# Transposing attention probabilities by row halves of the array, ahead of the step's scores

## The chip, the cores and the metric

The kernel runs on one core of one Trainium2 chip. The metric is the device time of one execution in microseconds (us). Engines are named as the profile names them: PE is TensorE's matrix multiply, PEld its weight load, DVE is VectorE, ACT is ScalarE, POOL is GpSimd, SP is SyncE, which issues the loads and stores.

## What is computed

One layer of an encoder, for a prompt of 512 tokens and a sample of 256 tokens, model width 1024, with the same weights. All data is fp32.

```
h = x @ w_in                                   # 1024 -> 3328 columns: q,k,v,gate of two mixers
A (8 heads): rotary q,k; three dilated windows, joined by their softmax denominators
B (8 query heads, 2 kv heads): RMS-norm of q,k per head, axial rotary, dense attention
per head:  s = q k^T / 8 (+ log of the number of windows that hold the pair, for A)
           p = exp(s - max) / sum ;  o = p v ;  out = o * silu(gate)
y = LayerNorm(2^0.25 * x + concat(out_A, out_B) @ w_out)
```

## The kernel before

Precision. Each fp32 operand is held as a rounded high part and a low part (value minus high part), and a product is made of two or three matmuls of these parts. Making a high part is a copy on ACT, making a low part a subtraction on DVE or POOL.

Stages. First the input is transposed and a few chunks of the input projection run alone. From 97 us to about 400 us attention runs in *steps*, and the remaining projection work is spread among them as filling. Then the output projection and the LayerNorm follow.

Attention. The 16 heads are taken in 8 pairs. A pair has 5 units (`UNITS`): four blocks of 128 prompt queries against 512 keys, and the sample's two blocks of 128 queries against 256 keys, taken as one unit. That makes 40 steps, `w = 5 * pair + k`; k = 4 is the sample's. `v = 2 * w + s` numbers the unit of head s of the pair. In a step, for each head s:

- `scores(w)` (L584): six matmuls (twelve for k = 4), of 64 rows each. The two heads lie on the two 64-row halves of the array. They write `s_ps[s]`.
- `mask_max` (L916, DVE): adds the mask, takes the row maximum and writes `prob`.
- `exps` (L756, ACT): exponentials in place, with row sums.
- `invert` (L944, DVE): reciprocal of the sums. `scale` (L1147, POOL): multiplies `prob` by it.
- One step later (`LAG` = 1): `prob_transposes` (L602, PE) turns the four 128x128 blocks of a head's `prob` into `pt_ps[s]`, `prob_high` (L765, ACT) copies them to `p_hi`, `prob_low` (L932, DVE) writes `p_lo`.
- `values(G, s, step)` (L609): o = p v for one head and two query blocks (or for the sample). It runs in the steps whose number ends the pair's block 1, block 3 or the sample, plus one. Then `copy_low` (ACT) and `mix` (DVE).

Orders. Each engine executes its own list in order, with semaphores between them. In step w of the loops:

- PE: `scores(w)`; `prob_transposes` of step w-1, head 0 then head 1; `t_batch` (transposes of the next pair's queries and keys, in steps k = 0, 2 and, from pair 3 on for mixer A, 3); the projection items due by `BESIDE`; `values` if due.
- ACT, for s = 0, 1: `prob_high` of step w-1, then `exps` of step w. Then `t_high`, the weights' high parts, the evacuations, `copy_low`.
- DVE: both `mask_max` of step w; then for s = 0, 1 `prob_low` of step w-1 and `invert` of step w. Then `t_low`, the projection's work (rotary products, gates, norms), `mix`.
- POOL: both `scale` of step w, then low parts of weights and rotary sums.

Waits. `scores(w)` waits for both maxima of step w-1. `prob_transposes(v)` waits for the scaling of v. `values` waits for the low parts, and for head 1 also for the `t_low` of its step (L622). `mask_max` waits for the transposes of the unit that used the `prob` buffer before, four units back.

In the text a step begins with the first weight load that PE issues for it: before the change that is the load of `scores(w)`, after it the load of the transposes.

Of the kernel before, what the change touches and what calls it, by code (L numbers as in the profile page):

```python
# [24 lines left out]
F32 = mybir.dt.float32  # L25
F32R = mybir.dt.float32r
# [119 lines left out]
def build(nc, x_prompt, x_sample, w_in, w_out, q_norm, k_norm, ln_g, ln_b, consts, y_prompt, y_sample):  # L146
    ctx = ExitStack()
    with ctx:
# [19 lines left out]
        k_hi = sb("k_hi", [P, 2, TOK], F32R)  # L168
        k_lo = sb("k_lo", [P, 2, TOK], F32R)
        v_st = sb("v_st", [P, 2, TILES, 2 * HEAD_DIM], F32R)  # L170
        p_hi = sb("p_hi", [P, 2, 2, SEQ], F32R)
        p_lo = sb("p_lo", [P, 2, 2, SEQ], F32R)
        h_a = sb("h_a", [P, TILES, D_MODEL])
        h_va = sb("h_va", [P, TILES, WIDTH_A])
        queries_b_at = place[0]
# [238 lines left out]
        def unit(v):  # L414

            w, s = divmod(v, 2)
            return *divmod(w, UNITS), s
# [85 lines left out]
        def _(pe):  # L503
# [95 lines left out]
                            if r == 2 and n == len(blocks) - 1:  # L599
                                ins.then_inc(s_ready, 1)  # L600

            def prob_transposes(v):  # L602
                pe.wait_ge(scaled, v + 1)
                if v >= 2:
                    pe.wait_ge(pt_lo_done, v - 1)
                transpose_batch(pt_ps[v % 2], [prob[:, v % PRING, n * P:(n + 1) * P] for n in range(4)]) \
                    .then_inc(pt_ready, 1)

            def values(G, s, step):  # L609


                p, k = divmod(G, GROUPS)
                kv = head_columns(2 * p + s)[3]
                if k == 0:
                    pe.wait_ge(v_split, kv + 1)
                if G:
                    pe.wait_ge(mixed, G)
                w = UNITS * p + min(2 * k + 1, QT)
                sample = k == GROUPS - 1
                pe.wait_ge(pt_lo_done, 2 * w + s + 1)  # L620
                if s:
                    pe.wait_ge(t_lo_done, batches_through(step))  # L622
                base, keys = (QT, ST) if sample else (0, QT)
                o = o_ps[s][:, 0:2 * P].rearrange("p (t q) -> p t q", t=2)
                for n in range(keys):
                    if sample:
                        hi, lo = (a[:, s, 0, :].rearrange("p (t n q) -> p t n q", n=ST, q=P)[:, :, n, :]
                                  for a in (p_hi, p_lo))
                    else:
                        hi, lo = (a[:, s, :, n * P:(n + 1) * P] for a in (p_hi, p_lo))  # L630
                    v = values_of(kv)[:, base + n, :]
                    passes = [(o, v, hi), (o[0:HEAD_DIM], v[:, 0:HEAD_DIM], lo)]
                    last = n == keys - 1
                    for out, lhs, rhs in passes[::-1] if last else passes:
                        ins = nc.tensor.matmul(out, lhs, rhs, start=(n == 0 and rhs is hi), stop=(last and rhs is hi))  # L635
                ins.then_inc(pv_done, 1)
# [12 lines left out]
            for b, item in zip(first, first_items):  # L649
                t_batch(b)  # L650
                project(*item)
            for w in range(STEPS):
                if w < NW:
                    scores(w)
                if LAG <= w < NW + LAG:
                    for s in range(2):
                        prob_transposes(2 * (w - LAG) + s)
                for b in steps[w]:
                    t_batch(b, w)
                for m, tiles in WIDE_AT.get(w, ()):  # L660
                    wide_tile(m, tiles)
                for item in items_at(w):
                    project(*item)
                for G in groups_at(w):
                    for s in range(2):
                        values(G, s, w)
# [30 lines left out]
        def _(act):  # L697
# [64 lines left out]
                                               accum_out=den[:, s, t:t + 1])  # L762
                ins.then_inc(exp_done, 1)

            def prob_high(v):  # L765
                act.wait_ge(pt_ready, v + 1)
                p, k, s = unit(v)
                if k % 2 == 0 and v >= 2:
                    act.wait_ge(pv_done, group_of(v - 2) + 1)
                nc.scalar.activation(p_hi[:, s, k % 2, :], pt_ps[s][:], ACT.Copy).then_inc(pt_hi_done, 1)  # L770

            def copy_low(G):

# [33 lines left out]
            for w in range(STEPS):  # L807
                for s in range(2):
                    if LAG <= w < NW + LAG:
                        prob_high(2 * (w - LAG) + s)  # L810
                    if w < NW:
                        exps(2 * w + s)
                for b in steps[w]:
                    t_high(b)
# [19 lines left out]
        def _(dve):  # L834
# [81 lines left out]
            def mask_max(v):  # L916
                p, k, s = unit(v)
                dve.wait_ge(s_ready, v + 1)
                if v >= PRING:
                    dve.wait_ge(pt_ready, v - PRING + 1)  # L920
                for t, a, z in rows_of(v):
                    if p >= PAIRS_B:
                        m0 = C_MASK + (QT - 1 - (t if t < QT else t - QT)) * P
# [5 lines left out]
                        scalar=-NEG_BIG, op0=ALU.add, op1=ALU.min, accum_out=nmax[:, s, t:t + 1])  # L929
                ins.then_inc(s_masked, 1)  # L930

            def prob_low(v):  # L932
                dve.wait_ge(pt_hi_done, v + 1)
                p, k, s = unit(v)
                nc.vector.tensor_tensor(p_lo[:, s, k % 2, :], pt_ps[s][:], p_hi[:, s, k % 2, :].bitcast(F32),  # L935
                                        ALU.subtract).then_inc(pt_lo_done, 1)

            def t_low(b):
                dve.wait_ge(t_hi_done, t_count[b] + 1)
# [70 lines left out]
            for b, item in zip(first, first_items):  # L1010
                t_low(b)
                after_projection(*item)
            for w in range(STEPS):
                if w < NW:
                    for s in range(2):
                        mask_max(2 * w + s)
                for s in range(2):
                    if LAG <= w < NW + LAG:
                        prob_low(2 * (w - LAG) + s)
                    if w < NW:  # L1020
                        invert(2 * w + s)
                for b in steps[w]:
                    t_low(b)
# [227 lines left out]
```

## Time and profile before

| | us |
|---|---|
| median of 3 runs | 478.27 (476.8 to 478.57) |
| the profiled execution | 480.86 |
| its span, first to last instruction | 479.0 |
| PE busy | 438.4 (92% of the span) |
| DVE busy | 282.1 (59%) |
| POOL busy | 240.6 (50%) |
| ACT busy | 217.0 (45%) |

The profiled execution took 1.9 us more than its span, and 2.6 us more than the median. Busy shares are means over stages that differ. A PE that is busy isn't PE at its peak, as the ends of matmuls are modelled and overlap.

### The profile page before, as it was taken

How to read it: one execution, taken by the hardware profiler on the slowest of the kernel's cores; microseconds unless marked ns; L12 is line 12 of the kernel's file. 1: busy time of each engine (PE TensorE's matmuls, PEld its weight loads, DVE VectorE, ACT ScalarE, POOL GpSimd, SP SyncE). 2: the span in 40 equal slices, each digit the busy share in tenths (PEclk: the TensorE clock that was granted, in tenths of full speed). 3: DMA queues.
4: the chain of work that ended last, by engine and by line, in shares of the span. 5: the costliest groups of instructions: out<-in, count | busy, mean ns of one | idle time of the engine just before them, and what ended most of it. 6: DMA issues, size and time to landing. Idle time of an engine off the chain costs nothing.

```text
span 479.0 us, 8874 instructions
## 1 busy us (share of the span) xinstructions
PE 438.4 (92%) x3310; PEld 403.8 (84%) x3310; DVE 282.1 (59%) x782; ACT 217.0 (45%) x499; POOL 240.6 (50%) x330
## 2 busy tenths in 40 slices
PE   1999979799889999999999999999899879999990
PEld 1999969787789999998899999999678659999990
DVE  1543675438978667464666767654576775433664
ACT  3342213443446455565555546555465774121222
POOL 1227944775644555334334854734523871455664
PEclk9999989899989999999999999999899898999996
DMA  6612212010201102001010101102000290231122
GB/s 237 252 44 62 71 30 85 22 45 23 67 8 37 46 24 65 26 22 50 28 58 22 49 23 42 45 23 67 1 23 23 73 325 1 80 96 45 68 107 90
DMA packets 23290, 29.99 MB, mean 63 GB/s; under 512 B 1872, under 2 KB 19408, under 8 KB 23248
## 3 DMA queue, kind: packets, MB, share of 16 engines
q1 hardware_dynamic: 22816, 29.30, 19.2%
q8 instruction: 26, 0.43, 0.4%
q10 hardware_dynamic: 432, 0.13, 0.1%
q14 instruction: 16, 0.13, 0.1%
HBM read 26.28 MB, written 3.15 MB: 61 GB/s over the span
## 4 chain that ended last, share of the span: by engine, by line
PE 67%; POOL 11%; DVE 8%; issue 6%; DMA 4%; ACT 4%; SPq 1%; ACTq 0%; DVEq 0%; POOLq 0%
PE bank L545 15%; PE bank L547 14%; PE bank L546 14%; PE bank L506 10%; PE bank L635 7%; PE bank L597 6%; DMA raw<-w_out 3%; POOL scr L1113 2%; DMA h_a<-x_prompt 2%; POOL tanh L1099 2%; POOL w_lo L1084 1%; DVE tmp_s L852 1%; ACT prob L761 1%; DVE h_qb L892 1%; DVE prob L927 1%
## 5 line engine op out<-in xcount | busy, mean ns | idle before, releaser
L545 PE MATMUL bank<-w_hi,t_lo 128*128 128x256 f32 x576 | 168.3, 292 | 2.7 <-POOL t_lo L1158 2.0
L546 PE MATMUL bank<-w_lo,t_hi 128*128 128x256 f32 x576 | 164.8, 286 | 0.0
L547 PE MATMUL bank<-w_hi,t_hi 128*128 128x256 f32 x576 | 164.7, 286 | 0.0
L1152 POOL TENSOR_SCALAR prob<-prob,den 128x512 f32<-128x512 f32 (+1 forms) x96 | 61.3, 643 | 117.0 <-DVE den L948 117.0
L545 PEld LDWEIGHTS bank<-w_hi,t_lo 128*128 128x128 f32 x576 | 112.3, 195 | 4.0 <-issue 1.4
L547 PEld LDWEIGHTS bank<-w_hi,t_hi 128*128 128x128 f32 x576 | 112.3, 195 | 0.0
L546 PEld LDWEIGHTS bank<-w_lo,t_hi 128*128 128x128 f32 x576 | 112.2, 195 | 0.0
L1084 POOL TENSOR_TENSOR w_lo<-raw,w_hi 128x512 fp32r<-128x512 f32 x52 | 67.4, 1306 | 35.2 <-ACT w_hi L714 34.6
L770 ACT ACTIVATE p_hi<-bank 128x512 fp32r<-128x512 f32 x80 | 47.2, 591 | 51.2 <-PE bank L506 51.1
L761 ACT ACTIVATE prob<-prob,nmax 128x512 f32<-128x512 f32 (+1 forms) x96 | 61.8, 645 | 15.9 <-DVE nmax L927 15.9
L714 ACT ACTIVATE w_hi<-raw 128x512 fp32r<-128x512 f32 x62 | 38.4, 629 | 48.9 <-DMA raw<-w_in 23.3
L935 DVE TENSOR_TENSOR p_lo<-bank,p_hi 128x512 fp32r<-128x512 f32 x80 | 55.0, 688 | 8.3 <-ACT p_hi L770 5.7
L506 PEld LDWEIGHTS bank<-cst,prob 128*128 128x128 f32 x320 | 35.9, 145 | 16.3 <-issue 11.0
L506 PE MATMUL bank<-cst,prob 128*128 128x128 f32 x320 | 46.3, 288 | 2.4 <-POOL prob L1152 2.4
L545 PE MATMUL bank<-t_hi,w_lo 128*128 128x256 f32 (+1 forms) x128 | 44.6, 349 | 3.8 <-DVE mix_t L908 3.8
L546 PE MATMUL bank<-t_lo,w_hi 128*128 128x256 f32 (+1 forms) x128 | 43.5, 340 | 0.0
L547 PE MATMUL bank<-t_hi,w_hi 128*128 128x256 f32 (+1 forms) x128 | 43.5, 340 | 0.0
L955 DVE TENSOR_TENSOR o_lo<-bank,o_lo 64x256 f32<-64x256 f32 x48 | 20.0, 417 | 33.1 <-ACT o_lo L776 32.5
L635 PE MATMUL bank<-p_hi,v_st 128*128 128x256 f32 x120 | 31.4, 300 | 3.9 <-DVE p_lo L935 2.0
L776 ACT ACTIVATE o_lo<-bank 64x256 f32<-64x256 f32 x48 | 18.3, 381 | 34.8 <-PE bank L635 34.0
L545 PEld LDWEIGHTS bank<-t_hi,w_lo 128*128 128x128 f32 x128 | 24.7, 193 | 6.8 <-DVE mix_t L908 4.3
L1038 DVE SCALAR_TENSOR_TENSOR h_a<-h_a,bank 128x256 f32<-128x256 f32 x24 | 10.0, 418 | 32.1 <-PE bank L547 32.1
(110 smaller groups left out, 753.6 us busy)
## 6 DMA issues: line engine op xcount, KB each, us to landing
raw<-w_in SPq DMA_DIRECT2D x50, 256.0 KB, 2.8
raw<-w_out SPq DMA_DIRECT2D x16, 256.0 KB, 3.0
h_a<-x_prompt SPq DMA_DIRECT2D x7, 512.0 KB, 6.9
h_a<-x_sample SPq DMA_DIRECT2D x4, 512.0 KB, 9.8
y_prompt<-h_a SPq DMA_DIRECT2D x8, 256.0 KB, 2.1
y_sample<-h_a SPq DMA_DIRECT2D x4, 256.0 KB, 2.1
cst<-consts SPq DMA_DIRECT2D x1, 960.0 KB, 9.7
h_a<-x_prompt SPq DMA_DIRECT2D x2, 256.0 KB, 3.6
```

Source lines behind the costliest of these rows:

```text
L506: ins = nc.tensor.transpose(dst[0:src.shape[-1], n * P:(n + 1) * P], src, ident)
L545: nc.tensor.matmul(out, a_lo, b_hi, start=(m == 0), stop=False)
L546: nc.tensor.matmul(out, a_hi, b_lo, start=False, stop=False)
L547: ins = nc.tensor.matmul(out, a_hi, b_hi, start=False, stop=(m == KT - 1))
L597: ins = nc.tensor.matmul(s_ps[s][:, at:at + k1 - k0], q[rows, p % 2, q0:q0 + P], key[rows, key_slot(p), k0:k1], start=(r == 0), stop=(r == 2))
L635: ins = nc.tensor.matmul(out, lhs, rhs, start=(n == 0 and rhs is hi), stop=(last and rhs is hi))
L714: nc.scalar.activation(w_slot(g)[0], raw_slot(g), ACT.Copy).then_inc(hi_done, 1)
L761: ins = nc.scalar.activation(e, e, ACT.Exp, scale=-1.0, bias=nmax[:, s, t:t + 1], accum_out=den[:, s, t:t + 1])
L770: nc.scalar.activation(p_hi[:, s, k % 2, :], pt_ps[s][:], ACT.Copy).then_inc(pt_hi_done, 1)
L935: nc.vector.tensor_tensor(p_lo[:, s, k % 2, :], pt_ps[s][:], p_hi[:, s, k % 2, :].bitcast(F32), ALU.subtract).then_inc(pt_lo_done, 1)
L1084: nc.gpsimd.tensor_tensor(w_slot(g)[1], raw_slot(g), w_slot(g)[0].bitcast(F32), ALU.subtract).then_inc(w_lo_pool, 1)
L1152: ins = nc.gpsimd.tensor_scalar(e, e, den[:, s, t:t + 1], 0.5, ALU.mult, ALU.mult)
```

## The change

The transposes of a step's probabilities move ahead of `scores(w)`, and both heads' are made together. Each 128x128 block is transposed in two matmuls of 64 rows (queries 0 to 63 and 64 to 127), one on each row half of the array: 16 matmuls in place of 8, each with 64 moving columns in place of 128. Row half `half` writes bank `pt_ps[half]`, which now holds 64 queries of both heads, where it held 128 queries of one. `p_hi` and `p_lo` have the same size and another order of axes, and `values` reads its moving operand as runs of 64 columns in place of 128. `prob_high` and `prob_low` go by halves. On ACT both `prob_high` now come ahead of both `exps`; on DVE both `prob_low` come ahead of both `mask_max`, and both `invert` follow. `values` waits for the low parts of both halves. The number of DMAs and their place on SP don't change.

```diff
--- before.py
+++ after.py
@@ -168,8 +168,9 @@
         k_hi = sb("k_hi", [P, 2, TOK], F32R)
         k_lo = sb("k_lo", [P, 2, TOK], F32R)
         v_st = sb("v_st", [P, 2, TILES, 2 * HEAD_DIM], F32R)
-        p_hi = sb("p_hi", [P, 2, 2, SEQ], F32R)
-        p_lo = sb("p_lo", [P, 2, 2, SEQ], F32R)
+
+        p_hi = sb("p_hi", [P, 2, 2, 2, 4, P // 2], F32R)
+        p_lo = sb("p_lo", [P, 2, 2, 2, 4, P // 2], F32R)
         h_a = sb("h_a", [P, TILES, D_MODEL])
         h_va = sb("h_va", [P, TILES, WIDTH_A])
         queries_b_at = place[0]
@@ -599,12 +600,22 @@
                             if r == 2 and n == len(blocks) - 1:
                                 ins.then_inc(s_ready, 1)
 
-            def prob_transposes(v):
-                pe.wait_ge(scaled, v + 1)
-                if v >= 2:
-                    pe.wait_ge(pt_lo_done, v - 1)
-                transpose_batch(pt_ps[v % 2], [prob[:, v % PRING, n * P:(n + 1) * P] for n in range(4)]) \
-                    .then_inc(pt_ready, 1)
+            def prob_transposes(w):
+
+
+                if w:
+                    pe.wait_ge(pt_lo_done, 2 * w)
+                for s in range(2):
+                    v = 2 * w + s
+                    pe.wait_ge(scaled, v + 1)
+                    for n in range(4):
+                        for half in range(2):
+                            rows = slice(P // 2 * half, P // 2 * (half + 1))
+                            at = (4 * s + n) * P // 2
+                            ins = nc.tensor.transpose(pt_ps[half][:, at:at + P // 2],
+                                                      prob[rows, v % PRING, n * P:(n + 1) * P], ident[rows, rows])
+                            if s == 1 and n == 3:
+                                ins.then_inc(pt_ready, 1)
 
             def values(G, s, step):
 
@@ -617,17 +628,17 @@
                     pe.wait_ge(mixed, G)
                 w = UNITS * p + min(2 * k + 1, QT)
                 sample = k == GROUPS - 1
-                pe.wait_ge(pt_lo_done, 2 * w + s + 1)
+                pe.wait_ge(pt_lo_done, 2 * w + 2)
                 if s:
                     pe.wait_ge(t_lo_done, batches_through(step))
                 base, keys = (QT, ST) if sample else (0, QT)
-                o = o_ps[s][:, 0:2 * P].rearrange("p (t q) -> p t q", t=2)
+                o = o_ps[s][:, 0:2 * P].rearrange("p (t h q) -> p t h q", t=2, h=2)
                 for n in range(keys):
                     if sample:
-                        hi, lo = (a[:, s, 0, :].rearrange("p (t n q) -> p t n q", n=ST, q=P)[:, :, n, :]
+                        hi, lo = (a[:, 0, :, s].rearrange("p h (t n) q -> p t n h q", n=ST)[:, :, n]
                                   for a in (p_hi, p_lo))
                     else:
-                        hi, lo = (a[:, s, :, n * P:(n + 1) * P] for a in (p_hi, p_lo))
+                        hi, lo = (a[:, :, :, s, n, :] for a in (p_hi, p_lo))
                     v = values_of(kv)[:, base + n, :]
                     passes = [(o, v, hi), (o[0:HEAD_DIM], v[:, 0:HEAD_DIM], lo)]
                     last = n == keys - 1
@@ -650,11 +661,10 @@
                 t_batch(b)
                 project(*item)
             for w in range(STEPS):
+                if LAG <= w < NW + LAG:
+                    prob_transposes(w - LAG)
                 if w < NW:
                     scores(w)
-                if LAG <= w < NW + LAG:
-                    for s in range(2):
-                        prob_transposes(2 * (w - LAG) + s)
                 for b in steps[w]:
                     t_batch(b, w)
                 for m, tiles in WIDE_AT.get(w, ()):
@@ -762,12 +772,13 @@
                                                accum_out=den[:, s, t:t + 1])
                 ins.then_inc(exp_done, 1)
 
-            def prob_high(v):
-                act.wait_ge(pt_ready, v + 1)
-                p, k, s = unit(v)
-                if k % 2 == 0 and v >= 2:
-                    act.wait_ge(pv_done, group_of(v - 2) + 1)
-                nc.scalar.activation(p_hi[:, s, k % 2, :], pt_ps[s][:], ACT.Copy).then_inc(pt_hi_done, 1)
+            def prob_high(w, half):
+                act.wait_ge(pt_ready, 2 * w + half + 1)
+                k = w % UNITS
+                if k % 2 == 0 and w:
+                    act.wait_ge(pv_done, group_of(2 * w - 1) + 1)
+                nc.scalar.activation(p_hi[:, k % 2, half].rearrange("p s n q -> p (s n q)"), pt_ps[half][:],
+                                     ACT.Copy).then_inc(pt_hi_done, 1)
 
             def copy_low(G):
 
@@ -807,8 +818,9 @@
             for w in range(STEPS):
                 for s in range(2):
                     if LAG <= w < NW + LAG:
-                        prob_high(2 * (w - LAG) + s)
-                    if w < NW:
+                        prob_high(w - LAG, s)
+                if w < NW:
+                    for s in range(2):
                         exps(2 * w + s)
                 for b in steps[w]:
                     t_high(b)
@@ -917,7 +929,8 @@
                 p, k, s = unit(v)
                 dve.wait_ge(s_ready, v + 1)
                 if v >= PRING:
-                    dve.wait_ge(pt_ready, v - PRING + 1)
+
+                    dve.wait_ge(pt_ready, 2 * ((v - PRING) // 2) + 2)
                 for t, a, z in rows_of(v):
                     if p >= PAIRS_B:
                         m0 = C_MASK + (QT - 1 - (t if t < QT else t - QT)) * P
@@ -929,11 +942,10 @@
                         scalar=-NEG_BIG, op0=ALU.add, op1=ALU.min, accum_out=nmax[:, s, t:t + 1])
                 ins.then_inc(s_masked, 1)
 
-            def prob_low(v):
-                dve.wait_ge(pt_hi_done, v + 1)
-                p, k, s = unit(v)
-                nc.vector.tensor_tensor(p_lo[:, s, k % 2, :], pt_ps[s][:], p_hi[:, s, k % 2, :].bitcast(F32),
-                                        ALU.subtract).then_inc(pt_lo_done, 1)
+            def prob_low(w, half):
+                dve.wait_ge(pt_hi_done, 2 * w + half + 1)
+                hi, lo = (a[:, w % UNITS % 2, half].rearrange("p s n q -> p (s n q)") for a in (p_hi, p_lo))
+                nc.vector.tensor_tensor(lo, pt_ps[half][:], hi.bitcast(F32), ALU.subtract).then_inc(pt_lo_done, 1)
 
             def t_low(b):
                 dve.wait_ge(t_hi_done, t_count[b] + 1)
@@ -1011,13 +1023,13 @@
                 t_low(b)
                 after_projection(*item)
             for w in range(STEPS):
+                for s in range(2):
+                    if LAG <= w < NW + LAG:
+                        prob_low(w - LAG, s)
                 if w < NW:
                     for s in range(2):
                         mask_max(2 * w + s)
-                for s in range(2):
-                    if LAG <= w < NW + LAG:
-                        prob_low(2 * (w - LAG) + s)
-                    if w < NW:
+                    for s in range(2):
                         invert(2 * w + s)
                 for b in steps[w]:
                     t_low(b)
```

## Rows read from the trace of the kernel before

**Rows 1.** Page, parts 1 and 2: TensorE's busy time; granted clock in slices.
```profile
PE 438.4 (92%) x3310; PEld 403.8 (84%) x3310; DVE 282.1 (59%) x782; ACT 217.0 (45%) x499; POOL 240.6 (50%) x330
PEclk9999989899989999999999999999899898999996
```

**Rows 2.** Waits of TensorE: who waited for whom, us, times, longest.
```profile
PE bank L597 <- DVE nmax L927: 4.2, 4, 2.0
```

**Rows 3.** Groups by line: tiles, shapes, count | busy us, mean ns | idle.
```profile
L506 PE MATMUL bank<-cst,prob 128*128 128x128 f32 x320 | 46.3, 288 | 2.4 <-POOL prob L1152 2.4
```

**Rows 4.** Timeline, step 13, TensorE: start us, duration us, engine, line, operation, count.
```profile
203.17 0.28 PE L635 MATMUL bank<-p_hi,v_st 128*128 128x256 f32 x1
203.38 0.19 PEld L597 LDWEIGHTS bank<-k_hi,q_lo 64*128 64x128 f32 x2
203.49 0.19 PEld L597 LDWEIGHTS bank<-k_lo,q_hi 64*128 64x128 f32 x2
203.95 0.40 PE L597 MATMUL bank<-k_hi,q_hi 64*128 64x512 f32 x2
204.27 1.09 PE L506 MATMUL bank<-cst,prob 128*128 128x128 f32 x8
205.12 0.36 PE L545 MATMUL bank<-w_hi,t_lo 128*128 128x256 f32 x1
```

**Rows 5.** Timeline, step 13, other engines; in brackets the idle time before.
```profile
204.69 0.68 DVE L927 CUSTOM_DVE_ANT_0 prob<-bank,zero 128x512 f32<-128x512 f32 x1
204.97 0.60 ACT L770 ACTIVATE p_hi<-bank 128x512 fp32r<-128x512 f32 x1 [1.10 <-PE bank L506]
205.46 0.71 ACT L761 ACTIVATE prob<-prob,nmax 128x512 f32<-128x512 f32 x1
205.91 0.69 DVE L935 TENSOR_TENSOR p_lo<-bank,p_hi 128x512 fp32r<-128x512 f32 x1
206.64 0.72 ACT L761 ACTIVATE prob<-prob,nmax 128x512 f32<-128x512 f32 x1
207.74 0.69 POOL L1152 TENSOR_SCALAR prob<-prob,den 128x512 f32<-128x512 f32 x1 [0.28 <-DVE den L948]
```

**Rows 6.** Timeline of step 0, where no transposed probabilities exist yet.
```profile
98.62 0.69 DVE L927 CUSTOM_DVE_ANT_0 prob<-bank,zero 128x512 f32<-128x512 f32 x1
99.36 0.72 ACT L761 ACTIVATE prob<-prob,nmax 128x512 f32<-128x512 f32 x1 [1.96 <-DVE nmax L927]
100.55 1.39 POOL L1152 TENSOR_SCALAR prob<-prob,den 128x512 f32<-128x512 f32 x2 [1.03 <-DVE den L948]
```

**Rows 7.** Timeline of step 14, a step with the sample's blocks.
```profile
212.22 0.50 ACT L761 ACTIVATE prob<-prob,nmax 128x256 f32<-128x256 f32 x1
213.11 0.94 POOL L1152 TENSOR_SCALAR prob<-prob,den 128x256 f32<-128x256 f32 x2 [0.52 <-DVE den L948]
```

**Rows 8.** Timeline: weight loads that open steps 0, 11, 12 and 39.
```profile
96.90 0.19 PEld L597 LDWEIGHTS bank<-k_hi,q_lo 64*128 64x128 f32 x2
188.83 0.19 PEld L597 LDWEIGHTS bank<-k_hi,q_lo 64*128 64x128 f32 x2
193.63 0.19 PEld L597 LDWEIGHTS bank<-k_hi,q_lo 64*128 64x128 f32 x2
388.12 0.18 PEld L597 LDWEIGHTS bank<-k_hi,q_lo 64*128 64x128 f32 x2 [0.73 <-DVE nmax L927]
```

**Rows 9.** Timeline of step 5: the queries' low part.
```profile
149.31 0.69 DVE L941 TENSOR_TENSOR q_lo<-bank,q_hi 128x512 fp32r<-128x512 f32 x1 [0.33 <-ACT q_hi L753]
```

**Rows 10.** Timeline of step 3: its first maximum, its second scaling.
```profile
132.34 0.68 DVE L927 CUSTOM_DVE_ANT_0 prob<-bank,zero 128x512 f32<-128x512 f32 x1
135.36 0.69 POOL L1152 TENSOR_SCALAR prob<-prob,den 128x512 f32<-128x512 f32 x1 [0.25 <-DVE den L948]
```

**Rows 11.** Timeline of step 34: second half of step 33's transposes.
```profile
360.09 0.66 PE L506 MATMUL bank<-cst,prob 128*128 128x128 f32 x4 [0.34 <-POOL prob L1152]
```

**Rows 12.** Windows: us, busy per engine, then the granted clock, DMA share, GB/s.
```profile
133.50:137.00 3.50, 3.30 (x21) 2.97 (x21) 3.41 (x16) 2.14 (x7) 2.12 (x3) 0.51 0.00 0
```

## The prediction

> **What bounds the kernel now.** I read the page first: TensorE is busy for 438.4 us of a 479.0 us span, at nearly full clock in almost every slice [rows 1]. So TensorE's list sets the time, and what counts is how long a step of attention is on it. The waits of TensorE come next: the scores waited for the maxima of the step before for 4.2 us in all, in four places [rows 2]. The chain behind a step is thus long enough to be seen, in a few steps. That sends one to the timeline of a short step, 13, first on TensorE [rows 4], then on the others [rows 5].
>
> On TensorE the step opens at 203.38, 0.21 after the last matmul of the values. The scores' last pair starts at 203.95, the transposes load at 204.27 (0.32 after that pair) and their eight matmuls take 0.85 us until the projection follows, 0.106 each. The first matmul of the projection is listed at 205.12 with 0.36 us where its like take 0.28, so it really starts at 205.20, when its weights are in. From the last matmul of the values to there: 2.03 us.
>
> On the others, from the step's start: maxima at 1.31 (held up by the mix before; 1.0 in steps without one), two of them in 1.22; high part of head 0 at 1.59; exponentials at 2.08 and 3.26; second scaling from 4.36 to 5.05. TensorE starts the next step at 4.79 and needs the scaled rows at 5.70, since the scores stand ahead of the transposes. **The spare time is 0.65 us, and 0.91 of it is the scores' cover.** The change takes that cover away.
>
> The lengths of steps 0 to 39, from the first load of one step to that of the next (40 such loads, the first and last and those of a short step are in [rows 8]), in us: 9.82, 11.26, 8.81, 6.91, 11.02; 6.16, 7.67, 6.87, 7.67, 6.68; 9.06, 4.80, 9.75, 4.79, 6.68; 11.63, 4.79, 12.57, 5.22, 9.56; 6.18, 7.68, 7.10, 8.10, 6.68; 9.06, 4.80, 9.98, 5.22, 9.56; 6.56, 8.38, 7.09, 2.67, 10.38; 5.75, 3.37, 6.56, 4.42; step 39 runs into the output projection.
>
> **The change on TensorE.** Removed: 8 full transposes per step at 0.106, 320 in all with 46.3 us busy [rows 3]. Added: 16 half ones, in 8 pairs. No row shows a fp32 transpose of 64 rows. Its price from above: that of two full ones in a row, 0.21 per pair, if the halves took turns. From below: what 64 of 128 columns take, 0.053. The nearest row is the scores', which are also pairs of 64 rows: both loads at 203.38, both done when the next two go out at 203.49 [rows 4]. So halves run together, and I take 0.058 per pair. The new order then gives, from the last matmul of the values: 0.21 to the first load, 0.06 for it, 0.41 for seven pairs, 0.11 for the scores' load, 0.46 for their matmuls, 0.32 for the change from halves to the full array, 0.11 for the projection's load: 1.67. Gain: 2.03 - 1.67 = 0.36 per step, 14.4 over 40. The change of array form costs the same number of times as before.
>
> The Trainium skill says in "TensorE: Matmul & The Clock Gate", section "LDWEIGHTS (loading the stationary operand)", that a load's time goes by its columns, not by its rows; then 16 half loads would be twice the loading. The scores' row shows two half loads in the time of one, so the trace speaks for the other reading; by the page's rule with the loads one after another the gain would be nil, which is the second rival below.
>
> The values' runs of 64 columns in place of 128: no row shows them. The values with two runs of 128 cost 0.117 a matmul, and the projection with one run of 256 costs 0.12, so runs have cost nothing so far; I take nothing, and up to 0.5 us in all on either side.
>
> **The change on the chain.** From the new step's start (first load of the transposes), with this trace's durations: last transpose starts at 0.46, first high part at 0.72 (0.26 later), second at 1.21, done at 1.80. Low part 0 at 1.34, low part 1 at 1.95, first maximum at 2.56 (0.61 apart, as two maxima are [rows 5]). The scores are done long before, at about 1.5. Exponentials 0.74 after the maximum (98.62 to 99.36 [rows 6]), at 3.30; the second 0.71 later, at 4.01. From there to the start of the second scaling 1.10, and 0.69 for it [rows 5]: **5.87**. Before it was 5.05. For the sample's unit: four exponentials of 0.49, the last at 4.77, from there to the scaling's end 1.83 [rows 7]: 6.66 with rounding, before 5.88.
>
> The next step's transposes need it first of all. Their first half can go before the second head is scaled, which gives back 0.23. Adding 0.06 from the scaling to the load, a step can't be shorter than 5.87 + 0.06 - 0.23 = 5.70 us (after the sample's unit 6.50). Behind the waiting transposes on TensorE stand the scores, the next pair's transposes, the projection: all of it waits.
>
> **The sum of the stalls**, each against the old length less 0.36:
> - Steps 11, 13, 16, 26 (4.44): 1.27 each, and 0.3 more in 16, where DVE comes late: 5.4.
> - Steps 18 and 28 (4.86): 0.85 each, 1.7.
> - Steps 9, 14, 24 (6.32 against 6.50) 0.5; step 35 0.3.
> - Values of head 1 wait for the queries' low part, which stands behind the exponentials and reciprocals. In step 5 it ends 5.28 after the step's start at 144.72 (149.31 + 0.69 [rows 9]), and the values of head 1 take the last 0.56 of the step's 6.16. It will end 0.81 later. Steps 5 and 20: 0.9 each; 7: 0.2; 22 and 32: 0.45 each; 30: 1.15. Together 4.05.
> - Steps 1 to 3, where DVE has a backlog of norms and rotations and maxima come 4 to 5.5 us into the step. The two low parts now stand ahead of the maxima (1.22), and DVE idles where they filled in: its list slips by 0.87, 1.6 and 2.35 us in three steps. The second scaling of step 3 ended at 136.05 [rows 10], now about 138.4, and the transposes then come ahead of scores, which had been done at 134.5. TensorE reaches the projection 2.95 us later than before, gains counted; 4.4 gross.
> - Steps 33 and 34: step 33 has no projection, and the second half of its transposes started at 360.09, with the scores of step 34 already behind them [rows 11]. Now they follow: projection 7.15 after step 33's start, before 5.54. 2.3 gross.
> - Steps 36 to 40, no or little filling: step 36's transposes end 0.3 us earlier, the scores of 37 and 38 come behind them; what follows waits for POOL's scaling and low parts. 2.6 gross.
>
> Sum: 21.2 of stalls against 14.4 gained: +6.8 us. The stalls cost clock too: the granted clock was 0.51, so 1.2 GHz and not 2.4, from 133.5 to 137.0 [rows 12], right after TensorE had waited for the maxima of step 3, of which the first began at 132.34 [rows 10]. Such a stretch costs up to 1.7 us of work. Idle stretches of about 3 us are new at step 33 and longer at 3, 30 and 36: +1.7, between 0 and 5. Together **+8.5 us**. The profiled execution at 480.86 would be 489.4; it stood 2.6 above the median, so on the median's scale 478.27 + 8.5 = 486.8.
>
> **Rivals.**
> - *Halves run together and the chain hardly binds.* If the early backlog, the two tails and the low-part waits cost only what the gain covers there, only the short steps stall (7.9 us): 478.3 - 14.4 + 7.9 = 471.8. With no stall at all (a chain under 4.4 us, the shortest steps less the gain) 464; the change is faster if a step may be shorter than some 5.1 us, since the 6.8 us above come from a dozen places that each shrink with it. For it: TensorE's busy share. Against it: the spare 0.65 us in step 13, which is a plain reading. Chance 0.10.
> - *Loads of the halves take turns.* A pair costs 0.11, no gain. The chain's end moves by 0.36 to 6.23, the shortest step is 5.86, and stalls come to about 17.7: with the clock 19.5, so 497.8. Against it: the scores' paired loads. Chance 0.08.
> - *Stalls and gain cancel* (477 to 480.5): if low parts and maxima follow closer than I have it, or the early steps lose nothing. Chance 0.12.
> - *The change does not take its place as written*: both halves ready only together is in the code, and I have counted with it. Nothing more.
>
> **How the numbers follow.** My forecast, the chain as the new bound of short steps, within 481 to 494: chance 0.68, the likeliest time 486.8. The rest (0.02) is beyond 500. The range 479 to 495 takes in the clock's 0 to 5, half of the cancelling case, and leaves out the first two rivals and the far end. About 0.5% is what a measurement of this kernel can tell from no change, so 475.9 to 480.7 is "same". Faster 0.12, same 0.12, slower 0.76.
>
> **What would show it.** In the profile after: 16 transposes' matmuls in about 0.7 us per step (if 1.1, the halves take turns); steps 11, 13, 16 and 26 of 5.7 us; waits of the probabilities' transposes for POOL's `prob` of some 12 us, where there were 2.4; a first maximum about 2.6 after the step's start in a quiet step; PE busy less by 10 to 15 us with the span longer. The prediction is wrong if short steps stay under 5.2 us, if the maxima start before the low parts are done, or if steps 1 to 3 and 33 to 39 together lose less than 2 us.

## The result, and the profile after

| | before | changed |
|---|---|---|
| median | 478.42 us (4 runs, 476.8 to 480.45) | 495.02 us (4 runs, 491.53 to 495.31) |
| profiled execution | 480.86 us, span 479.0 | 494.95 us, span 493.1 |

The ratio is 1.032 (95% interval 1.028 to 1.035): **slower by 3.2%**, about 15.2 us. The two medians lie 16.6 us apart; the ratio is an estimate of its own and not their quotient. Slower was forecast, by 8.5 us, with 486.8 as the likeliest time, 481 to 494 at a chance of 0.68, and a range of 479 to 495. The median lies on the upper edge of that range (the ratio, on the prediction's scale, gives 493.5), and nearer to the 497.8 of the rival in which the loads take turns than to the forecast. The time alone wouldn't tell the two apart; the rows below do. A run more than 1.5% above the fastest of its kernel is left out of medians and ratios, which below takes two of the ten runs of the row halves alone.

The page of the changed kernel, against [rows 1]:

```profile
span 493.1 us, 9475 instructions
...
PE 433.8 (88%) x3630; PEld 395.6 (80%) x3630; DVE 280.5 (57%) x782; ACT 219.0 (44%) x499; POOL 240.2 (49%) x330
...
PEclk9999979999789999999999999999799778999996
```

TensorE is busy 4.6 us less, over a span 14.1 us longer. Its waits (who waited for whom, us in all, times, the longest):

```profile
PE bank L615 <- POOL prob L1164: 18.5, 13, 5.3
PE bank L646 <- DVE q_lo L953: 5.8, 4, 2.7
...
PE bank L646 <- DVE p_lo L948: 2.9, 3, 1.5
```

Before, the scores waited 4.2 us for the maxima [rows 2] and the transposes 2.4 for POOL [rows 3]. Now the transposes of the probabilities wait 18.5 us for POOL's scaling, 13 times. Two groups of part 5 of the page (busy, mean ns of one | idle before, what ended it):

```profile
L771 ACT ACTIVATE prob<-prob,nmax 128x512 f32<-128x512 f32 (+1 forms) x96 | 61.7, 643 | 72.0 <-DVE nmax L940 72.0
...
L615 PE MATMUL bank<-cst,prob 64*128 64x64 f32 x640 | 33.6, 242 | 19.4 <-POOL prob L1164 18.5
```

The exponentials on ACT sat 72.0 us behind the maxima (15.9 before); the transposes are 640 now, 33.6 us busy against 46.3 [rows 3].

Step 13 again, now from its first load at 208.07 to that of step 14 at 213.29. TensorE, against [rows 4]:

```profile
207.86 0.28 PE L646 MATMUL bank<-p_hi,v_st 128*128 128x256 f32 x1
208.07 0.71 PE L615 MATMUL bank<-cst,prob 64*128 64x64 f32 x16
208.59 0.48 PE L598 MATMUL bank<-k_hi,q_lo 64*128 64x512 f32 x2
...
209.14 0.40 PE L598 MATMUL bank<-k_hi,q_hi 64*128 64x512 f32 x2
209.47 0.39 PE L546 MATMUL bank<-w_hi,t_lo 128*128 128x256 f32 x1
...
213.33 0.46 PE L615 MATMUL bank<-cst,prob 64*128 64x64 f32 x8 [0.71 <-POOL prob L1164]
213.94 0.46 PE L615 MATMUL bank<-cst,prob 64*128 64x64 f32 x8 [0.15 <-POOL prob L1164]
214.21 0.36 PE L598 MATMUL bank<-k_hi,q_lo 64*128 64x256 f32 x2
```

The values' last matmul is at 207.86, and the projection really starts at 209.47 + 0.39 - 0.28 = 209.58: 1.72 us, where it was 2.03. Then the next step's first half of the transposes comes at 213.33 after 0.71 us of idle time, the second at 213.94, and the scores behind them. The step takes 5.22 us by its first loads, where it took 4.79; and in the next one 0.61 lies between the two heads' transposes, where 0.25 would do. The other engines in the same step, against [rows 5], DVE (low parts, first maximum), ACT (high parts, two exponentials), POOL (both scalings):

```profile
209.45 1.29 DVE L948 TENSOR_TENSOR p_lo<-bank,p_hi 128x512 fp32r<-128x512 f32 x2
210.66 0.68 DVE L940 CUSTOM_DVE_ANT_0 prob<-bank,zero 128x512 f32<-128x512 f32 x1
```

```profile
208.82 1.09 ACT L780 ACTIVATE p_hi<-bank 128x512 fp32r<-128x512 f32 x2 [0.26 <-PE bank L615]
211.38 0.72 ACT L771 ACTIVATE prob<-prob,nmax 128x512 f32<-128x512 f32 x1 [1.47 <-DVE nmax L940]
...
212.10 0.71 ACT L771 ACTIVATE prob<-prob,nmax 128x512 f32<-128x512 f32 x1
```

```profile
212.49 1.39 POOL L1164 TENSOR_SCALAR prob<-prob,den 128x512 f32<-128x512 f32 x2 [6.73 <-DVE den L960]
```

From the step's start at 208.07: high parts 0.75, low parts 1.38, first maximum 2.59, exponentials 3.31 and 4.03, end of the scaling 212.49 + 1.39 - 208.07 = 5.81. It was 5.05.

### The profile page after: what moved, and what is told of

Read it like the earlier page. It is cut to its first block, busy times and chain, and to the rows that moved or that the text cites. A ratio compares the mean times of both kernels' runs of the same rounds, so it can differ in the third digit from the quotient of the medians.

```text
span 493.1 us, 9475 instructions
## 1 busy us (share of the span) xinstructions
PE 433.8 (88%) x3630; PEld 395.6 (80%) x3630; DVE 280.5 (57%) x782; ACT 219.0 (44%) x499; POOL 240.2 (49%) x330
## 4 chain that ended last, share of the span: by engine, by line
PE 47%; DVE 17%; POOL 12%; ACT 9%; issue 7%; DMA 5%; SPq 1%; ACTq 0%; DVEq 0%; POOLq 0%
PE bank L546 12%; PE bank L547 11%; PE bank L548 11%; PE bank L646 6%; ACT prob L771 5%; POOL prob L1164 3%; DVE p_lo L948 3%; PE bank L598 3%; PE bank L615 3%; DVE prob L940 3%; DMA raw<-w_out 3%; POOL scr L1125 2%; DMA cst<-consts 2%; PE bank L507 2%; POOL w_lo L1096 2%
## 5 line engine op out<-in xcount | busy, mean ns | idle before, releaser
L1164 POOL TENSOR_SCALAR prob<-prob,den 128x512 f32<-128x512 f32 (+1 forms) x96 | 60.3, 633 | 139.8 <-DVE den L960 139.2
L948 DVE TENSOR_TENSOR p_lo<-bank,p_hi 128x512 fp32r<-128x512 f32 x80 | 51.4, 683 | 17.3 <-ACT p_hi L780 17.0
L780 ACT ACTIVATE p_hi<-bank 128x512 fp32r<-128x512 f32 x80 | 43.4, 595 | 25.9 <-PE bank L615 25.7
L615 PE MATMUL bank<-cst,prob 64*128 64x64 f32 x640 | 33.6, 242 | 19.4 <-POOL prob L1164 18.5
L546 PE MATMUL bank<-t_hi,w_lo 128*128 128x256 f32 (+1 forms) x128 | 46.2, 361 | 3.4 <-DVE mix_t L920 3.4
L615 PEld LDWEIGHTS bank<-cst,prob 64*128 64x128 f32 x640 | 26.3, 148 | 28.2 <-issue 21.3
L547 PE MATMUL bank<-t_lo,w_hi 128*128 128x256 f32 (+1 forms) x128 | 44.9, 350 | 0.0
L960 DVE RECIPROCAL den<-den 128x1 f32<-128x1 f32 (+1 forms) x80 | 13.1, 164 | 36.4 <-ACT prob L771 36.4
L646 PEld LDWEIGHTS bank<-p_hi,v_st 128*128 128x128 f32 x120 | 23.5, 204 | 10.7 <-issue 10.7
```

What stands on the lines that cost most here:

```text
L546: nc.tensor.matmul(out, a_lo, b_hi, start=(m == 0), stop=False)
L547: nc.tensor.matmul(out, a_hi, b_lo, start=False, stop=False)
L615: ins = nc.tensor.transpose(pt_ps[half][:, at:at + P // 2], prob[rows, v % PRING, n * P:(n + 1) * P], ident[rows, rows])
L780: nc.scalar.activation(p_hi[:, k % 2, half].rearrange("p s n q -> p (s n q)"), pt_ps[half][:], ACT.Copy).then_inc(pt_hi_done, 1)
L948: nc.vector.tensor_tensor(lo, pt_ps[half][:], hi.bitcast(F32), ALU.subtract).then_inc(pt_lo_done, 1)
L1164: ins = nc.gpsimd.tensor_scalar(e, e, den[:, s, t:t + 1], 0.5, ALU.mult, ALU.mult)
```

## The experiments

In the diffs below, `-` and `+` are against the kernel that the paragraph names. The kernel before, timed beside each of them, stood at 478.1 to 478.7. Ratios are to that time; differences between two experiments are of medians, and the runs of one kernel spread over 1 to 7 us, so that a difference of 1 or 2 us says little.

**Row halves alone.** The changed kernel with the three old orders.

```diff
                 if w < NW:
                     scores(w)
+                if LAG <= w < NW + LAG:
+                    prob_transposes(w - LAG)      # by halves
...
                 for s in range(2):                # ScalarE
                     if LAG <= w < NW + LAG:
                         prob_high(w - LAG, s)
                     if w < NW:
                         exps(2 * w + s)
...
                     for s in range(2):            # VectorE
                         mask_max(2 * w + s)
                 for s in range(2):
                     if LAG <= w < NW + LAG:
                         prob_low(w - LAG, s)
                     if w < NW:
                         invert(2 * w + s)
```

> Only the transposes by row halves; all orders as in the kernel before (scores first, maxima ahead of low parts, high parts and exponentials in turn). Theory 1 (halves run together at 0.058 us a pair, and the loss of the change comes from its orders): the gain of about 0.35 us per step stands alone, 40 x 0.35 = 14 us, the second scaling still ends 5.05 us after the scores' first load, short steps take 4.44 us, time 464 (461 to 468). Rival (the halves' gain is real only ahead of the scores, or both heads' transposes waiting for each other cost as much): within 2 us of the kernel before. Rival (values with runs of 64 columns cost time): values' matmuls above 0.12 us each.

Measured: 475.28 us, ratio 0.992 (0.988 to 0.997). TensorE in its step 13:

```profile
201.50 0.28 PE L646 MATMUL bank<-p_hi,v_st 128*128 128x256 f32 x1
201.71 0.51 PE L598 MATMUL bank<-k_hi,q_lo 64*128 64x512 f32 x2
...
202.50 0.68 PE L615 MATMUL bank<-cst,prob 64*128 64x64 f32 x16
203.11 0.38 PE L546 MATMUL bank<-w_hi,t_lo 128*128 128x256 f32 x1
```

From 201.50 to the projection's real start at 203.11 + 0.38 - 0.28 = 203.21: 1.71 us, so 0.32 is saved in this step. Steps 5 to 29 save 0.13 to 0.38 each, 7.2 in all, so 0.29 in the mean (the sample's steps and those behind them 0.2). The second scaling ends at 5.03 and the short steps take 4.45 to 4.47, as expected (5.05 and 4.44). The mechanism is as expected and the time is not: 3.1 us gained by the medians, 3.8 by the ratio (1.5 to 6.0 by its interval), not 14. The first rival is near in time, but the steps do show the gain. The last rival falls: values read with runs of 64 columns take no more (the second row below: 281 ns each; in the kernel before 279).

```profile
L615 PE MATMUL bank<-cst,prob 64*128 64x64 f32 x640 | 28.3, 227 | 2.7 <-POOL prob L1163 2.7
...
L646 PE MATMUL bank<-p_hi,v_more 128*128 128x256 f32 x40 | 9.6, 281 | 0.0
```

**Orders alone.** The kernel before with the three new orders, full transposes.

```diff
+                if LAG <= w < NW + LAG:
+                    for s in range(2):
+                        prob_transposes(2 * (w - LAG) + s)
                 if w < NW:
                     scores(w)
-                if LAG <= w < NW + LAG:
-                    for s in range(2):
-                        prob_transposes(2 * (w - LAG) + s)
```

> Only the orders of the change: transposes ahead of scores, high parts ahead of exponentials, low parts ahead of maxima; the transposes stay eight of 128 rows and 128 columns per step. Theory 1: nothing gained on TensorE, second scaling ends about 6.2 us after the step's first load, shortest step about 5.9 us, and the clock falls as often as in the changed kernel: 500 (495 to 506), above the changed kernel. Rival (halves are not what gains, the changed kernel's losses are all): within 3 us of the changed kernel's 495.

Measured: 499.21 us, ratio 1.042 (1.035 to 1.049), as expected. The transposes, ahead of the scores:

```profile
208.74 1.03 PE L506 MATMUL bank<-cst,prob 128*128 128x128 f32 x8
209.70 0.50 PE L597 MATMUL bank<-k_hi,q_lo 64*128 64x512 f32 x2
```

They take 0.96 us to the scores' first matmul, where the halves took 0.52 (208.07 to 208.59). The second scaling ends at 5.94 to 6.25 in its short steps, where I had about 6.2; the high part of head 0 starts at 0.74, since with one head in a bank it need not wait for the transposes of head 1. So the halves are worth 4.2 us inside the new orders (499.2 against 495.0) and 3.1 inside the old (478.3 against 475.3), which is the same within the spread of the runs, and the orders cost 20.9 with full transposes and 19.7 with halves.

**New order on TensorE, old lists on ScalarE and VectorE.** The diff is the ScalarE and VectorE part of the first experiment's.

> The changed kernel with the old lists on ScalarE and VectorE: half transposes still ahead of the scores on TensorE, but maxima ahead of the low parts again and high parts and exponentials in turn. Theory 1 (low parts ahead of the maxima are a large part of the loss): first maximum at about 1.5 us after the step's start in place of 2.6, second scaling ends at 5.25, shortest step 5.1; 474 (470 to 480). Rival (the lost cover of the scores alone is the loss): 488 to 496.

Measured: 482.97 us, ratio 1.010 (1.007 to 1.012); between the two expectations. The chain did what theory 1 said. Its step 13 starts at 204.32; the first maximum comes at 1.49, and a low part follows the two maxima, at 2.72:

```profile
205.81 0.69 DVE L939 CUSTOM_DVE_ANT_0 prob<-bank,zero 128x512 f32<-128x512 f32 x1
...
207.04 0.69 DVE L947 TENSOR_TENSOR p_lo<-bank,p_hi 128x512 fp32r<-128x512 f32 x1
```

The scaling ends at 5.22 (expected 5.25). The expectation put the lost cover at 10 us on top of 14 us of gain; the gain is 3 by the first experiment. Counted from there: transposes ahead of the scores cost 7.7 us (483.0 against 475.3), **low parts ahead of the maxima and both high parts ahead of the exponentials another 12.1** (495.0 against 483.0). The two were not tried apart.

**Fillers in the long waits of the changed kernel.**

```diff
+            def fill(count):
+                for _ in range(count):
+                    nc.tensor.transpose(pt_ps[0][:, 0:P], ident, ident)
...
+                fill({3: 20, 33: 26, 36: 44, 38: 26}.get(w, 0))     # in prob_transposes(w)
+                        if s:
+                            fill({2: 14, 30: 20}.get(w, 0))         # between the heads' values
```

> The changed kernel with useless transposes of the identity put into six of its long waits on TensorE (14 to 44 of them, 0.11 us each, sized to 80 to 90% of the wait: values of head 1 in steps 2 and 30, transposes of steps 3, 33, 36 and 38). Theory (the clock's falls after long idle time cost about half of the 34 us at 1.2 GHz that the changed kernel shows in the attention stage, where the kernel before shows 17): the stretches at 1.2 GHz fall to 17 us or less and the time to 490 (487 to 492). Rival (the clock's cost is hidden by the chain, since the waiting is not on TensorE's work): 494 to 497, whatever the clock.

Measured: 491.45 us, ratio 1.028 (1.021 to 1.035). The mean granted clock of the attention stage rose to 0.99 and the time fell, by 3.6 us. One filler was too long:

```profile
381.95 0.40 PE L598 MATMUL bank<-k_hi,q_hi 64*128 64x512 f32 x2
385.08 6.69 PE L605 MATMUL bank<-cst 128*128 128x128 f32 x44 [2.74 <-DVE p_lo L955]
391.70 0.71 PE L620 MATMUL bank<-cst,prob 64*128 64x64 f32 x16
```

The 44 useless transposes could start only at 385.08 and took 6.69 us, so that the step's own transposes came 11.0 us after the step's start at 380.68, where the changed kernel needed 6.9. The granted clock was 0.51 from 385.2 to 388.6 and 1.00 from 388.8 to 391.6, while TensorE ran nothing but these transposes: they start 0.213 us apart at first and 0.109 at the end.

**The same with shorter fillers**: `{3: 18, 33: 24, 36: 16, 38: 18}` in `prob_transposes`.

> The changed kernel with fillers again, shorter ones: 18, 24, 16 and 18 useless transposes ahead of the probabilities' transposes of steps 3, 33, 36 and 38 (before: 20, 26, 44 and 26, of which the 44 ran past the wait and moved step 37 by some 3 us), 14 and 20 ahead of head 1's values in steps 2 and 30. Theory (the clock's falls cost the changed kernel about 7 us, and the first set gave 3.6 of them because one filler was too long): 488 (486 to 490), step 36 at 7 us again. Rival (the chain hides the clock's loss, and 491 was what the clock can give): 491 to 494.

Measured: 488.09 us, ratio 1.020 (1.017 to 1.023), as the theory said. Holding the clock up gives the changed kernel 6.9 us by the medians (495.0 against 488.1), 5.7 by the ratios.

**Fillers in the kernel before**, fitted to its own waits.

```diff
+                if w in {4: 8, 37: 10}:                             # in scores(w)
+                    pe.wait_ge(mixed, sums_before(w))
+                    fill(o_ps[0], {4: 8, 37: 10}[w])
...
+                if s == 0:                                          # in values, step
+                    fill(o_ps[0], {2: 8, 30: 7, 37: 4}.get(step, 0))
                 pe.wait_ge(pt_lo_done, 2 * w + s + 1)
                 if s:
+                    fill(pt_ps[0], {2: 3, 30: 10}.get(step, 0))
```

> The kernel before with useless transposes in its own long waits (8 ahead of the values of step 2, 3 ahead of head 1's there, 8 ahead of the scores of step 4, 7 and 10 in the values of step 30, 10 ahead of the scores of step 37, 4 ahead of its values). With the clock held up in both, the difference to the row halves alone is the halves' own worth. Theory: 474.5 (472 to 477), and the halves with fillers are then 5 to 9 us below. Rival (fillers only delay the step): 478 to 481.

Measured: 475.78 us, ratio 0.995 (0.993 to 0.998). Holding the clock up gives the kernel before 2.3 us.

**Fillers with the row halves alone**: as in the last, with `{4: 8, 37: 16}` ahead of the scores, `{2: 18, 30: 16, 37: 20}` ahead of head 0's values, `{2: 4, 30: 4}` ahead of head 1's.

> Row halves alone with the old orders, and useless transposes (0.11 us each) in its long waits: 18 ahead of the values of step 2, 8 ahead of the scores of step 4, 16 and 4 in the values of step 30, 16 ahead of the scores of step 37, 20 ahead of the values of step 37, 4 ahead of head 1's values of step 2. Theory (the halves save 0.35 us in quiet steps, and the clock takes part of it back because TensorE is busy less in the windows that were just busy enough): stretches at 1.2 GHz in the attention stage fall from 27 us to 10 or less and the time to 470 (466 to 473), faster than both kernels. Rival (the steps without filling are bound by the other engines, and the clock doesn't matter there): 474 to 477.

Measured: 469.39 us, ratio 0.981 (0.978 to 0.984): faster than both kernels, as expected. With the clock up in both, the halves are worth 475.8 - 469.4 = 6.4 us, not 3.

The windows of the attention stage show what the fillers did. Each row is the same view of one kernel (us; busy us and instructions of PE, PEld, DVE, ACT, POOL; granted clock; DMA share; GB/s). Before, changed, halves alone:

```profile
97.00:400.00 303.00, 289.89 (x2184) 260.31 (x2185) 198.00 (x564) 166.30 (x408) 156.73 (x196) 0.97 0.16 48
```

```profile
97.00:414.00 317.00, 285.59 (x2507) 252.97 (x2507) 196.52 (x565) 168.12 (x408) 156.44 (x196) 0.95 0.15 46
```

```profile
97.00:400.00 303.00, 284.96 (x2561) 261.40 (x2560) 199.57 (x572) 170.86 (x415) 156.24 (x197) 0.96 0.16 48
```

With fillers: changed, halves alone, before:

```profile
97.00:400.00 303.00, 280.81 (x2560) 250.05 (x2558) 190.49 (x548) 163.10 (x395) 150.19 (x189) 0.99 0.16 48
```

```profile
97.00:400.00 303.00, 293.59 (x2682) 269.38 (x2683) 203.29 (x579) 171.30 (x415) 157.78 (x196) 0.99 0.17 50
```

```profile
97.00:400.00 303.00, 294.01 (x2274) 264.26 (x2273) 201.10 (x571) 168.55 (x412) 156.10 (x196) 1.00 0.16 48
```

A mean of 0.97 over 303 us is some 18 us at 1.2 GHz in place of 2.4; 0.95 over the changed kernel's 317 is some 32, 0.96 over 303 some 24; with fillers it is 0.99 to 1.00. With fillers the windows hold more matmuls and the span went down.

**Two more fillers** in step 39 of that kernel.

```diff
+                    if s and w in (38,):                    # in prob_transposes
+                        pe.wait_ge(mixed, sums_before(w + 1))
+                        fill(o_ps[0], 5)
...
+                if w == 39:
+                    fill(o_ps[0], 11)
                 for m, tiles in WIDE_AT.get(w, ()):
```

> The row halves with the old orders and fillers, with two more fillers in step 39, where the trace of that kernel shows the clock down for 6.8 us from 380.2: 5 useless transposes between the two heads' transposes, 11 ahead of the output projection's next slice. Theory (the clock's fall at the end of the attention still costs up to 3 us): 467 (465.5 to 468.5). Rival (that stretch is bound by GpSimd's low parts): 469 to 470, as without them.

Measured: 468.19 us, ratio 0.979 (0.976 to 0.982). Between the two expectations, and its interval overlaps the last one's: whether these two fillers give anything is open. The profiled span was 464.8 against 467.5, with the clock up at 380. It is the fastest version that was run.

**Old orders at both ends of the changed kernel**: the transposes, high parts and low parts go in the new order in steps 5 to 32, in the old one in steps 0 to 4 and from 33 on.

```diff
-                if LAG <= w < NW + LAG:
+                if 5 <= w < 33:
                     prob_transposes(w - LAG)
                 if w < NW:
                     scores(w)
+                if not 5 <= w < 33 and LAG <= w < NW + LAG:
+                    prob_transposes(w - LAG)
```

> The changed kernel with the old orders on TensorE, ScalarE and VectorE in steps 0 to 4 and from 33 on, the new orders in steps 5 to 32; row halves throughout. Theory (two thirds of the loss lie in the dozen steps where VectorE comes late or where there is no filling, and the middle loses some 3 to 4 us against the kernel before): 482 (479 to 485). Rival (the loss is that of the short steps in the middle): 488 to 493.

Measured: 486.74 us, ratio 1.016 (1.011 to 1.020). Neither: the ends hold 8.3 us of the orders' 19.7 (495.0 against 486.7) and the middle 11.5 (486.7 against 475.3). I had the middle at 3 to 4, which is its loss *against the kernel before*; against the halves alone, the gain that the orders give up there, some 0.3 a step, counts too. The transposes still wait for POOL:

```profile
PE bank L615 <- POOL prob L1171: 7.3, 14, 1.0
```

## Why the prediction was off in size, step by step

- **The new bound of short steps: right.** The scaling was to end at 5.87 and ends at 5.81; the terms as the prediction lists them, 4.01 + 1.10 + 0.69, come to 5.80. First maximum 2.56 and 2.59; exponentials 3.30, 4.01 and 3.31, 4.03; after the sample's blocks 6.66 (6.60 by the listed terms) and 6.69. From one step's last transpose to the next's, steps 11, 13, 16 and 26 grew by 0.9, 0.8, 1.1 and 0.9 us, where the sum had 0.9 for each and 1.2 for 16. But by their first loads these steps take 5.30, 5.22, 5.51 and 5.28 us and not 5.7, just above the 5.2 below which the prediction was to be wrong: the transposes of head 0 start as soon as its own scaling is done, and the rest of the stall stands in the next step, ahead of those of head 1.
- **Other signs**: the transposes waited 18.5 us for POOL, where some 12 were forecast. PE is busy 4.6 us less and not 10 to 15, though the transposes alone take 12.7 less (33.6 against 46.3); the longer stretches at 1.2 GHz, in which every matmul takes longer, fit the difference.
- **Price of the half transposes: right.** Sixteen take 0.71 us and the scores follow at 0.52, so a pair is 0.06 us (forecast 0.058); the best steps save 0.32 to 0.38, forecast 0.36, but the mean of steps 5 to 29 is 0.29. The loads of the two halves go together. So the rival in which the loads take turns is out. The Trainium skill's rule ("TensorE: Matmul & The Clock Gate", section "LDWEIGHTS (loading the stationary operand)") that a load's time goes by its columns stands for one load, and the trace agrees: a load of 64 rows and 128 columns takes 148 ns in the mean, one of 128 rows took 145. Two on different row halves overlap, as this row shows.
- **Waits of head 1's values for the queries' low part: right.** Steps 5 and 20 each grew by 0.65 us net, forecast 0.55.
- **Steps 33 and 34**: 1.6 forecast net, 2.8 measured with the clock down for a part of it, 1.5 between the two kernels with fillers: right.
- **Up to step 36 the sum holds.** With the clock held up (changed kernel with fillers against the kernel before with fillers, both counted from step 0's last scores) step 36 starts 6.9 us later; the sum had 6.0.
- **The step that failed is the tail, steps 36 to 40**, sized at +0.8 net (2.6 gross). With the clock up the changed kernel loses 5.7 more from there to the end. The entry works out no chain for these steps. DVE doesn't arrive there at 1.3 us: in the kernel before, the first maximum of step 36 came at 2.02 and that of step 38 at 3.07 after the start. DVE of the changed kernel in step 36, which starts at 384.52:

```profile
385.68 0.85 DVE L967 TENSOR_TENSOR o_lo<-bank,o_lo 64x256 f32<-64x256 f32 x2
386.56 1.12 DVE L970 TENSOR_TENSOR mix_t<-o_lo,mix_t 128x256 f32<-128x256 f32 x1
387.60 1.27 DVE L948 TENSOR_TENSOR p_lo<-bank,p_hi 128x512 fp32r<-128x512 f32 x2
388.80 0.68 DVE L940 CUSTOM_DVE_ANT_0 prob<-bank,cst 128x512 f32<-128x512 f32 x1
```

The same in the kernel before, whose step 36 starts at 373.77:

```profile
374.74 1.12 DVE L958 TENSOR_TENSOR mix_t<-o_lo,mix_t 128x256 f32<-128x256 f32 x1
375.79 0.68 DVE L927 CUSTOM_DVE_ANT_0 prob<-bank,cst 128x512 f32<-128x512 f32 x1
```

The mix of the values (L970, before L958) takes 1.12 us in both, where it takes 0.43 in step 13. The change brings two other things: the mix ends at 3.16 after the step's start, where it ended at 2.09, and behind it come the low parts first, 1.2 us, so that the maximum comes at 4.28 in place of 2.02 and the second scaling ends at 7.50 in place of 5.73. In step 38 it is 7.5 again, and 8.8 with fillers. TensorE meanwhile:

```profile
385.79 0.40 PE L598 MATMUL bank<-k_hi,q_hi 64*128 64x512 f32 x2
391.46 1.30 PE L615 MATMUL bank<-cst,prob 64*128 64x64 f32 x16 [5.27 <-POOL prob L1164]
```

  5.27 us idle. Where DVE comes late and TensorE has no filling, the two low parts (1.2 us) go straight into the time. I had reckoned so for steps 1 to 3 and not for 36 to 39.
- **The clock was sized at +1.7, between 0 and 5; it cost 4.6** by the medians (6.9 in the changed kernel less 2.3 before), 3.5 by the ratios.
- The two errors together: 4.9 + 2.9 = 7.8 us. The forecast of +8.5 lacks 8.1 by the medians and 6.7 by the ratio, so the account closes, but no closer than the spread of the runs allows. The direction came from the right mechanism; that the range just holds the time, with two terms this far short, is luck.
- How the loss is shared between tail and clock is that of the kernels with fillers, and the changed kernel has fillers in the tail itself. In the two kernels as they are, the changed one is 9.7 us behind at the start of step 36 and loses 3.3 more to the end, with stretches at 1.2 GHz in both tails.

One thing the sum passed over: the halves' 14.4 us was never to be had. At the mean of 0.29 a step it would be 11.6. Alone and with the clock up, they give 9.1 us by step 36 (steps 1 to 4 and 34, bound by DVE or the chain, give little or nothing), and 3.3 us go again in the tail, where TensorE isn't the bound; the medians give 6.4. Without fillers about 3.3 us more of it goes to the clock (6.4 against 3.1), with an interval of some 3 us either way. That the halves leave TensorE idle just where the clock then falls is a reading that fits the mean clocks, 0.96 against 0.97, and was not tried by itself.

## What to carry to other kernels

Before work is put ahead of something that runs while its input is made, measure the spare time of every step and not of one: here a cover of 0.9 us was given up for 0.36 us of work, with 0.65 us to spare in the shortest steps. On an in-order engine an operation put ahead of one on the critical path delays that one by about its own length: here by 1.1 us (first maximum 2.59 in place of 1.49). The time pays for it where no spare time is left, in the short steps and where that engine arrives late; list its arrival for each step. And where the tensor engine waits for 2 to 3 us at a time, useless matmuls sized to the wait can be worth more than a saved matmul: 2.3 to 7 us here, if they are shorter than the wait.

## What was not expected of the hardware

- 64-row transposes of fp32 on the two row halves, of 64 moving columns each, run at 0.06 us a pair, a little over half the price of a full one of 128 columns, 0.106.
- Useless transposes of the identity kept the granted clock at 2.4 GHz across most waits of 2 to 5 us: in the changed kernel's attention stage the mean rose from 0.95 to 0.99, one stretch at 1.2 GHz was left (0.50 from 381.0 to 384.4), and the time fell by 6.9 us. In the first set of fillers the clock came back to 1.00 while only such transposes ran.
- The same DVE operation (L970, 128x256) took 0.43 us in step 13, 1.12 in step 36 and 2.06 in step 38, in both kernels. Of its 48 executions in the two traces those that overlap no two-input operation of POOL (TENSOR_TENSOR) take 0.42 to 0.43; every one of 0.55 us or more overlaps one, and the 2.06 us overlap it for 1.78. No experiment moved the POOL work away, so the cause is not shown, only that the two come together.
